# Ending an encoder trunk token tile by token tile: the last two weight units and the final norm

**Trace summary.** One profiled execution on the slowest core, in us unless ns is written; L12 is line 12 of the kernel. 1 busy time (PEld: TensorE's weight loads), 2 busy tenths in 40 slices (PEclk: granted clock), 3 DMA queues, 4 the chain that ended last, 5 costly groups with the idle time before them and its releaser, 6 DMA issues.

```text
span 2178.6 us, 30915 instructions
## 1 busy us (share of the span) xinstructions
PE 2158.3 (99%) x11180; PEld 1841.2 (85%) x11180; DVE 1388.0 (64%) x1934; ACT 1022.7 (47%) x1442; POOL 16.9 (1%) x30
## 2 busy tenths in 40 slices
PE   9999999999999999999999999999999999999997
PEld 7888888888888888888888888888888888888886
DVE  6777656755764665675567777657646656755754
ACT  6444445443543443454444544455434434434543
POOL 1000000000000000000000000000000000000000
PEclk9999999999999999999999999999999999999999
DMA  9444346555555555555554444545555555555552
GB/s 377 176 166 172 136 176 229 182 195 193 184 193 193 193 193 193 184 185 191 183 184 162 174 167 174 191 176 193 193 193 182 191 192 187 193 193 193 188 197 98
DMA packets 63268, 409.19 MB, mean 188 GB/s; under 512 B 6836, under 2 KB 12212, under 8 KB 15182
## 3 DMA queue, kind: packets, MB, share of 16 engines
q1 hardware_dynamic: 59614, 402.46, 51.4%
q10 hardware_dynamic: 2944, 3.44, 0.5%
q0 software_dynamic: 624, 2.11, 0.3%
HBM read 405.84 MB, written 2.14 MB: 187 GB/s over the span
## 4 chain that ended last, share of the span: by engine, by line
PE 63%; issue 33%; DMA 1%; DVE 1%; ACT 1%; SPq 0%; POOL 0%; ACTq 0%; DVEq 0%; POOLq 0%
PE acc L1043 20%; PE acc L1047 10%; PE ps_scores L1075 4%; PE ps_scores L1076 4%; PE ps_scores L1077 4%; PE ps_v L1075 3%; PE ps_v L1076 3%; PE ps_v L1077 3%; PE acc L1075 1%; PE acc L1077 1%; PE acc L1076 1%; PE ps_aux L1075 1%; PE ps_aux L1076 1%; PE ps_aux L1077 1%; PE ps_o L1134 1%
## 5 line engine op out<-in xcount | busy, mean ns | idle before, releaser
L657 DVE TENSOR_TENSOR w_lo<-raw,w_hi 128x1024 fp32r<-128x1024 f32 x744 | 908.7, 1224 | 522.7 <-ACT w_hi L359 519.8
L359 ACT ACTIVATE w_hi<-raw 128x1024 fp32r<-128x1024 f32 x744 | 787.1, 1058 | 639.4 <-PE ps_scores L1077 251.8
L1043 PE MATMUL acc<-gx,w_hi 128*128 128x512 f32 x3008 | 947.5, 396 | 0.0
L1047 PEld LDWEIGHTS acc<-gx,w_lo 128*128 128x128 f32 x3008 | 565.0, 188 | 133.2
L1047 PE MATMUL acc<-gx,w_lo 128*128 128x256 f32 x3008 | 591.3, 278 | 0.0
L1043 PEld LDWEIGHTS acc<-gx,w_hi 128*128 128x128 f32 x3008 | 460.4, 189 | 2.2
L1075 PE MATMUL ps_scores<-w_hi,mid 128*128 128x512 f32 x640 | 249.5, 390 | 0.0
L1077 PE MATMUL ps_scores<-w_hi,mid 128*128 128x512 f32 x640 | 249.0, 389 | 0.0
L1076 PE MATMUL ps_scores<-w_lo,mid 128*128 128x512 f32 x640 | 249.0, 389 | 0.0
L366 ACT ACTIVATE copied<-acc 128x256 f32<-128x256 f32 x188 | 72.0, 383 | 319.6 <-PE acc L1047 319.6
L690 DVE TENSOR_TENSOR summed<-acc,copied 128x256 f32<-128x256 f32 x188 | 79.8, 424 | 181.4 <-ACT copied L366 179.9
(11 more groups left out here) (172 smaller groups left out, 1613.8 us busy)
## 6 DMA issues: line engine op xcount, KB each, us to landing
raw<-weights_dram SPq DMA_DIRECT2D x372, 1024.0 KB, 4.8
raw<-opening_dram SPq DMA_DIRECT2D x7, 512.0 KB, 9.2
x<-x_tok_dram SPq DMA_DIRECT2D x2, 1024.0 KB, 13.1
bias<-bias_line SPq DMA_DIRECT2D x2, 1024.0 KB, 13.6
bias<-bias_line ACTq DMA_DIRECT2D x2, 1024.0 KB, 8.8
bias<-x_fm_dram SPq DMA_DIRECT2D x7, 256.0 KB, 9.3
bias<-bias_line SPq DMA_DIRECT2D x2, 512.0 KB, 7.5
bias<-final_gain_dram POOLq DMA_DIRECT2D x1, 1024.0 KB, 7.4
```

Of the source, the lines that this page charges most:

```text
L359: act.activation(w_hi[:, n % RING, :], raw[:, u % RAW_SLOTS, part * HALF:(part + 1) * HALF], ACT.Copy).then_inc(hi_ready, 1)
L657: dve.tensor_tensor(w_lo[:, n % RING, :], raw[:, u % RAW_SLOTS, part * HALF:(part + 1) * HALF], w_hi[:, n % RING, :].bitcast(F32), ALU.sub ...
L1043: pe.matmul(acc[w % 2][:], w_hi[:, n % RING, j * P:(j + 1) * P], gx[:, kt, :], start=kt == 0, stop=False)
L1047: ins = pe.matmul(acc[w % 2][:, SEQ:], w_lo[:, n % RING, i * P:(i + 1) * P], gx[:, kts[i], 0:SEQ], start=False, stop=kts[i] == KT - 1)
```

**Timings so far.**

| | before |
|---|---|
| time, median of 3 (lowest to highest) | 2180.75 us (2180.3 to 2181.35) |
| profiled execution: its own time | 2180.37 us |
| profiled execution: span | 2178.6 us |
| TensorE matmul busy | 2158.3 us, 99% |
| TensorE weight load busy | 1841.2 us, 85% |
| VectorE busy | 1388.0 us, 64% |
| ScalarE busy | 1022.7 us, 47% |
| GpSimd busy | 16.9 us, 1% |
| mean granted TensorE clock | 0.998 |

**Task.**

```python
def rmsnorm(x, g):
    xf = x.astype(jnp.float32)
    y = xf * lax.rsqrt(jnp.mean(xf * xf, axis=-1, keepdims=True) + NORM_EPS)
    return (y * g.astype(jnp.float32)).astype(x.dtype)
...
def sqrelu_mlp(h, w1, w2):
    return jnp.square(jax.nn.relu(h @ w1)) @ w2
...
        x = x + sqrelu_mlp(rmsnorm(x, norm_ffn_g[i]), w_ff1[i], w_ff2[i])
    return rmsnorm(x, norm_final_g)
```

**Modification.** The 48 products of the last two units (12 a half, four halves) are regrouped: the 24 of tile 0 first, over all four halves, then the 24 of tile 1. They leave the general stage for a loop at the end, with a semaphore for each tile. The squares are scaled by 1/sqrt(2048) on ScalarE and EPS stands in a fifth column of `token_parts`, so that one reduction gives the mean; this holds for all five norms. In the final norm the reduction, the power, the scaling and the store run for tile 0 and then for tile 1. The shares of the scaling are dealt anew: tile 0 is cut between ScalarE and VectorE in halves of 1,024 columns, tile 1 into 768 (ScalarE), 512 (GpSimd) and 768 (VectorE).

```diff
--- before.py
+++ after.py
@@ -105,9 +105,9 @@
 SQUARES = QT * COL_GROUPS
 
 BIAS_FIRST = 4
-Y_DVE = ((1, 0, D // 2), (1, D // 2, D))
-Y_ACT = ((0, WIDE, 3 * WIDE), (0, 3 * WIDE, D))
-Y_POOL = ((0, 0, WIDE),)
+Y_DVE = ((0, D // 2, D), (1, 10 * P, D))
+Y_ACT = ((0, 0, D // 2), (1, 0, 6 * P))
+Y_POOL = ((1, 6 * P, 10 * P),)
 
 
 def trunk(nc, x_fm, x_tok, opening, weights, gains, final_gain, subln, lambdas, table, w_fnet, onehot, a_head_row,
@@ -164,8 +164,7 @@
         proj_full = relu
         squares_out = mixed[:].rearrange("p t c -> p (t c)")
         rstd = sb("rstd", [P, SEQ])
-        token_parts = sb("token_parts", [P, QT, COL_GROUPS])
-        token_sum = sb("token_sum", [P, QT])
+        token_parts = sb("token_parts", [P, QT, COL_GROUPS + 1])
         mean_sq = sb("mean_sq", [P, QT])
         rstd_col = sb("rstd_col", [P, QT])
         q_t = sb("q_t", [P, 2, SEQ], F32R)
@@ -220,9 +219,9 @@
         squared = sem("squared")
         mid_hi, mid_ready = sem("mid_hi"), sem("mid_ready")
         gx_hi, gx_ready = sem("gx_hi"), sem("gx_ready")
-        first_rows_done = sem("first_rows_done")
+        first_rows_done, last_rows_done = sem("first_rows_done"), sem("last_rows_done")
         x_done, turned = sem("x_done"), sem("turned")
-        sq_done, tokens_summed = sem("sq_done"), sem("tokens_summed")
+        sq_done = sem("sq_done")
         mean_ready, inv_ready = sem("mean_ready"), sem("inv_ready")
         bcast_ready, rstd_ready = sem("bcast_ready"), sem("rstd_ready")
         v_first_done, v_hi_ready, v_split = sem("v_first_done"), sem("v_hi_ready"), sem("v_split")
@@ -309,6 +308,7 @@
         @block.gpsimd
         def _(pool):
             pool.memset(ones[:], 1.0)
+            pool.memset(token_parts[:, :, COL_GROUPS:], EPS)
             pool.memset(minus_half[:], -0.5).then_inc(ones_ready, 1)
             pool.dma_start(tab[0:BUCKETS, :], table).then_inc(tab_landed, 16)
             pool.dma_start(tab[BUCKETS:BUCKETS + 1, :], a_head_row).then_inc(tab_landed, 16)
@@ -336,9 +336,12 @@
             pool.wait_ge(o_ready, HEADS)
             pool.dma_start(gain_row, bass.AP(final_gain.tensor, 0, [[0, P], [1, D]])).then_inc(gain_row_landed, 16)
             token_inverse(N_FFN1)
-            token_inverse(N_FINAL)
-
-            pool.wait_ge(inv_ready, N_FINAL + 1)
+            for t in range(QT):
+                pool.wait_ge(mean_ready, N_FINAL + t + 1)
+                pool.tensor_tensor(rstd_col[:, t:t + 1], mean_sq[:, t:t + 1], minus_half[:, t:t + 1], ALU.pow
+                                   ).then_inc(inv_ready, 1)
+
+            pool.wait_ge(inv_ready, N_FINAL + QT)
             pool.wait_ge(y_gained, QT * (COL_GROUPS - 1))
             for t, lo, hi in Y_POOL:
                 pool.tensor_tensor(y[:, t, lo:hi], y[:, t, lo:hi], rstd_col[:, t:t + 1].to_broadcast([P, hi - lo]),
@@ -398,7 +401,7 @@
 
                 if count:
                     act.wait_ge(sq_done, count)
-                act.activation(squares_out, x[:, t, columns(g)], ACT.Square, accum_out=token_parts[:, t, g:g + 1]
+                act.activation(squares_out, x[:, t, columns(g)], ACT.Square, scale=1.0 / math.sqrt(D), accum_out=token_parts[:, t, g:g + 1]
                                ).then_inc(sq_done, 1)
 
             def squares(n, group, g):
@@ -633,15 +636,15 @@
                 for q in range(4):
                     u = UNITS - KT + 4 * g + q
                     quarter(u, first=[squares(N_FINAL, G_LAST + g - 1, g - 1)] if g and q == 0 else [], split=u + 2 < UNITS)
-            squares(N_FINAL, G_LAST + COL_GROUPS - 1, COL_GROUPS - 1)()
-
-            act.wait_ge(inv_ready, N_FINAL + 1)
-            for i, (t, lo, hi) in enumerate(Y_ACT):
-                act.wait_ge(y_gained, QT * (COL_GROUPS - 1) + i)
-                act.activation(y[:, t, lo:hi], y[:, t, lo:hi], ACT.Copy, scale=rstd_col[:, t:t + 1]
+            last = COL_GROUPS - 1
+            for t, rows in enumerate(Y_ACT):
+                act.wait_ge(x_done, QT * (G_LAST + last) + t + 1)
+                square_tokens(SQUARES * N_FINAL + QT * last + t, t, last)
+                act.wait_ge(inv_ready, N_FINAL + t + 1)
+                act.wait_ge(y_gained, QT * last)
+                act.activation(y[:, t, rows[1]:rows[2]], y[:, t, rows[1]:rows[2]], ACT.Copy, scale=rstd_col[:, t:t + 1]
                                ).then_inc(y_act_ready, 1)
-            for i, rows in enumerate(Y_ACT):
-                act.wait_ge(y_act_ready, i + 1)
+                act.wait_ge(y_act_ready, t + 1)
                 store_rows(act, *rows)
             for i, rows in enumerate(Y_POOL):
                 act.wait_ge(y_pool_ready, i + 1)
@@ -744,10 +747,7 @@
 
                 def step():
                     dve.wait_ge(sq_done, SQUARES * (n + 1))
-                    dve.tensor_reduce(token_sum[:], token_parts[:], AX_X, ALU.add).then_inc(tokens_summed, 1)
-                    dve.wait_ge(tokens_summed, n + 1)
-                    dve.tensor_scalar(mean_sq[:], token_sum[:], 1.0 / D, EPS, ALU.mult, ALU.add
-                                      ).then_inc(mean_ready, 1)
+                    dve.tensor_reduce(mean_sq[:], token_parts[:], AX_X, ALU.add).then_inc(mean_ready, 1)
                 return step
 
             def token_rstd(n):
@@ -797,6 +797,7 @@
                 dve.wait_ge(open_hi, k + 1)
                 dve.tensor_tensor(lo_open[:, k % OPEN_RING, :], raw_open[:, k, :],
                                   hi_open[:, k % OPEN_RING, :].bitcast(F32), ALU.subtract).then_inc(open_lo, 1)
+            dve.wait_ge(ones_ready, 1)
             dve.wait_ge(small_landed, 16 * 3)
             dve.tensor_tensor(lam_prod[:], lam_in[:, 0:4:2], lam_in[:, 1:4:2], ALU.mult).then_inc(lam_steps, 1)
             dve.tensor_scalar(sub_gain[:], sub_gain_in[:], 1.0 - LAMBDA_INIT, None, ALU.mult).then_inc(lam_steps, 1)
@@ -1017,14 +1018,20 @@
             for g in range(COL_GROUPS):
                 for part in range(4):
                     u = UNITS - KT + 4 * g + part
-                    quarter(u, first=[add_group(u, G_LAST + g, g, ffn_banks)] if part == 3 else [],
-                            second=[gain_group(g - 1)] if g and part == 0 else [], split=u + 2 < UNITS)
-            gained(0, COL_GROUPS - 1)
-            token_stats(N_FINAL)()
-            gained(1, COL_GROUPS - 1)
-            dve.wait_ge(inv_ready, N_FINAL + 1)
-            dve.wait_ge(y_gained, QT * COL_GROUPS)
-            for t, lo, hi in Y_DVE:
+                    if u < UNITS - 2:
+                        quarter(u, first=[add_group(u, G_LAST + g, g, ffn_banks)] if part == 3 else [],
+                                second=[gain_group(g - 1)] if g and part == 0 else [])
+            last = COL_GROUPS - 1
+            for t, (_, lo, hi) in enumerate(Y_DVE):
+                dve.wait_ge(*((first_rows_done, G_LAST + COL_GROUPS), (last_rows_done, 1))[t])
+                dve.tensor_tensor(x[:, t, columns(last)], x[:, t, columns(last)], ffn_banks[last][t], ALU.add
+                                  ).then_inc(x_done, 1)
+                gained(t, last)
+                dve.wait_ge(sq_done, SQUARES * N_FINAL + QT * last + t + 1)
+                dve.tensor_reduce(mean_sq[:, t:t + 1], token_parts[:, t:t + 1, :], AX_X, ALU.add
+                                  ).then_inc(mean_ready, 1)
+                dve.wait_ge(inv_ready, N_FINAL + t + 1)
+                dve.wait_ge(y_gained, QT * last + t + 1)
                 dve.tensor_scalar(y[:, t, lo:hi], y[:, t, lo:hi], rstd_col[:, t:t + 1], None, ALU.mult
                                   ).then_inc(y_ready, 1)
 
@@ -1271,6 +1278,8 @@
                         extra = hooks[q] if g == 0 else none
                         if g and q == 0 and n is not None:
                             extra = dict(middle=[turn_group(n, g0 + g - 1, g - 1)])
+                        if u >= UNITS - 2:
+                            continue
                         quarter(u, q, mid, banks[g], first_rows_done, free=free[g], tiles=tiles, order=order, **extra)
 
             def both(count):
@@ -1410,6 +1419,21 @@
                        MID_FF1 + KT * (FF_CHUNKS - 1))
 
 
+            for t in range(QT):
+                bank, done = ffn_banks[COL_GROUPS - 1][t], (first_rows_done, last_rows_done)[t]
+                for part in range(RING):
+                    n = 2 * (UNITS - 2) + part
+                    if t == 0:
+                        pe.wait_ge(lo_ready, n + 1 - N0)
+                    for i in range(2):
+                        tile, cols = KT // 2 + 2 * part + i, slice(i * WIDE, (i + 1) * WIDE)
+                        hi, lo = (mid[:, tile, a * SEQ + t * P:a * SEQ + (t + 1) * P] for a in range(2))
+                        pe.matmul(bank, hi, w_hi[:, n % RING, cols], start=False, stop=False)
+                        pe.matmul(bank, hi, w_lo[:, n % RING, cols], start=False, stop=False)
+                        ins = pe.matmul(bank, lo, w_hi[:, n % RING, cols], start=False, stop=tile == KT - 1)
```

(3 more changed lines are left out.)

**Estimate beforehand.** TensorE's products bound the kernel until about 2166.7, then a serial tail of 11.9 us. Mean 0.2, scaling 0.25 and stores 2.6 sum to 3.05 us, 3.3 with a quicker power: 2177.4 us, between 2176.2 and 2178.6.

**After the run.** Run time stayed within half a per cent, down by 0.15%.

| | before | after |
|---|---|---|
| time, median (lowest to highest) | 2180.65 us (2180.17 to 2181.59), 21 runs | 2177.38 us (2176.81 to 2180.05), 21 runs |
| profiled execution: span | 2178.6 us | 2175.3 us |
| from VectorE's addition of tile 1 to the end of the span | 11.9 us | 8.5 us |

The ratio is 0.9985, with a 95% interval of 0.9979 to 0.9992. The kernel became 3.27 us shorter: faster beyond its interval, by less than 0.2%. Of the 21 times of the kernel after, 20 lie between 2176.81 and 2178.07 us; why one took 2180.05 is not known. In the profiled executions all of the gain lies behind the last product.

The account below looks back on a forecast made before the run.

Parts of the forecast that it names:

- TensorE ends where it did, with no stall: Product count unchanged, so the last product stays at about 2166.7; tile 0 needs the fourth half at 2159.9, there at 2158.14.
- Tile 0's add, norm and scaling take about 4 us and its stores are out before tile 1's results exist: Tile 0, complete near 2161.2: about 4 us of add, squares, mean, power, scaling and its 1 MB of stores leave the path.
- VectorE could be held by tile 0's waits when tile 1 is complete, but has some 1.5 us of slack: Risk past 2166.7, as VectorE works in order; one way to a kernel slower by over 0.2%, chance 0.03.
- The mean gives 0.2 us: Tile 1's final norm: one operation of 0.17 us goes with its hand-over, 0.2 us less.
- The power stays near 1.05 us, with up to a quarter of a microsecond more to gain: Tile 1's final norm: power left at 1.05 us; quicker if right behind the first, making 3.3 us in all.
- The scaling ahead of the first store gives 0.25 us, with GpSimd's 512 columns hidden beside it: Tile 1: 768 columns instead of 1,024 before the first store, about 0.9 us instead of 1.15; GpSimd's 512 hide beside them.
- The stores give 2.6 us: Final transfer behind the last result shrinks from 2 MB to 1 MB, 2.6 us less at 401 GB/s.
- What follows the last byte stays: End of the tail: the stretch behind the last byte of the stores is unchanged.

**Why the prediction was right, and which term was off.**

The forecast was 2177.4 us, within 0.2% of before; the time is 2177.38 us, down from 2180.65. **The main cause** is that the last product no longer has 2 MB of stores behind it but 1 MB: the final transfer took 2.71 us instead of 5.34. With tile 0's stores held back to the end and all else as changed, the kernel took 2179.6 us, so 2.2 of the 3.27 us hang on it. It needs both halves of the change. The regrouped products alone left the time where it was (2180.77 beside 2180.86), and the new norm without the regrouping took 2179.49.

- *TensorE ends where it did, with no stall.* Right. VectorE had the last product's result at 2166.7 and 2166.8 in the two traces. Tile 0's products need the fourth half of the weights at 2159.8, and VectorE had it at 2158.2.
- *Tile 0's add, norm and scaling take about 4 us and its stores are out before tile 1's results exist.* Right: 3.5 us, and its bytes ended at 2167.9, where tile 1's first scaled columns were there at 2170.0.
- *VectorE could be held by tile 0's waits when tile 1 is complete, but has some 1.5 us of slack.* It had 2.38. The danger is real without the new order of products: with the changed norm, but each half giving six products of tile 0 and six of tile 1 as before, VectorE came to tile 1 late by 1.6 us, and the kernel took 2179.49 us.
- *The mean gives 0.2 us.* Right: 0.21. The four earlier norms gave nothing that shows: the last product ended where it had.
- *The power stays near 1.05 us, with up to a quarter of a microsecond more to gain.* This is the mis-sized term: it fell to 0.55 us and gave 0.51. The reason given, that the second power comes right behind the first, was not it: the first took 0.55 us too, after 699 us without GpSimd work. The old power had been slow because VectorE multiplied by the gain beside it. With that multiplication moved ahead of the mean in the kernel before, the power took 0.69 us; the other 0.14 us goes with one column instead of two. The hint lay in the trace before: the four earlier powers of that shape took 0.69 to 0.71, one of them also after 708 us in which GpSimd did nothing. According to the Trainium skill's page "SBUF — State Buffer", section "Who interferes with whom", a VectorE instruction with two SBUF inputs contends with a GpSimd instruction that reads SBUF; by that rule, the trace agrees, 1.05 us against 0.69.
- *The scaling ahead of the first store gives 0.25 us, with GpSimd's 512 columns hidden beside it.* The size was right (0.21), the second half was not: VectorE took 1.50 us for 768 columns beside GpSimd, and 0.89 us for 1,280 when GpSimd had none. It did not lengthen the transfer, because ScalarE's store opens it and VectorE's part was ready before the DMA engines ran dry. Yet with GpSimd's columns given to VectorE the kernel took 2176.6 us, 0.8 less (timed in another session), and its tail 7.8 us instead of 8.5; by the packets' times about 0.3 us of that is a last store packet no longer held up by a packet of instructions, and the rest stays open. The same section of the Trainium skill says, of a VectorE mode that uses two ports, that the engine that issues first holds the shared pair for the whole instruction and the other blocks; the trace agrees with the blocking, as VectorE ended 0.4 us after GpSimd, but by its records VectorE had started first, by 0.05 us, and whether the scaling runs in that mode the trace does not tell.
- *The stores give 2.6 us.* Right: 2.63 in the traces.
- *What follows the last byte stays.* Nearly: from the end of the stream of bytes to the end of the span it went from 1.52 to 1.68 us.

The terms add up to 3.4 us on the tail; the forecast was 3.3. The extra of the power, 0.25 over what was allowed for it, was mostly taken back by the stretch behind the stream of bytes (0.16). That the time met the forecast within 0.02 us is therefore partly luck.

**What to carry to other kernels.**

At the end of a kernel, count what stands in series behind the last product: here 11.9 us, nearly half of it a 2 MB store at about 395 GB/s. Reordering the last products so that a part of the output is complete early cost nothing on TensorE here, but it pays only with a tail that is cut the same way, and only by as much as the other engines can finish before the last part arrives. And where GpSimd has a short operation on the critical path, keep VectorE's work with two inputs in SBUF away from it; a share of a scaling given to GpSimd can cost VectorE more than it saves (1.50 us for 768 columns with it, 0.89 for 1,280 without).

**What the runs showed of the hardware that was not expected.**

- VectorE and GpSimd hold each other up. The power of 128x2 elements took 1.05 us beside VectorE's multiplication of two SBUF operands and 0.69 us without; VectorE's scaling of 768 columns took 1.50 us beside GpSimd's of 512 columns, and 1,280 columns took 0.89 us alone. ScalarE was not touched: 0.94 us for 768 columns in both.
- GpSimd's power is mostly fixed cost: 0.55 us for one column, 0.69 to 0.73 us for two; an estimate from these two sizes is some 0.4 us fixed.
- Among the last packets of the final store runs one of 8 KB from the instruction queue. It took 0.31 us in the changed kernel, and one store packet of 3 KB started only when it had ended, 0.4 us after the rest of the stream. In the kernel without GpSimd's share it started behind the last store packet and held none up. That one packet waits for the other is read from their times, as the traces name no single DMA engine.
- Behind the start of the last store packet the span went on for 1.2 us in the kernel before, 1.3 in the changed kernel, and 1.0 in the ones with held-back stores and without GpSimd's share. The differences were not isolated. The Trainium skill's page "DMA: Bandwidth & Descriptors", section "Anatomy of one DMA — SWDGE (gpsimd) path", puts most of the fixed cost of a transfer issued by GpSimd on the receipt of the last write; these stores went out through the queues of SyncE and ScalarE, and a stretch behind the last packet is seen there too.
